# Eight modulation chunks go from the second mixer of a fused transformer kernel into its first feed-forward, and eight of the next batch take their place

## The chip, the cores and the metric

The kernel runs on one core of a Trainium2 chip. The metric is device time in microseconds (us) of one execution; the kernel before takes 2060.85 us (median of three runs, 2060.04 to 2062.87).

The engines are called by the names that the profile gives them: PE is the tensor engine (matmul), PEld its weight load, DVE the vector engine, ACT the scalar engine, POOL the general-purpose one, and SP the engine whose queue issues the weight transfers.

## The reference: two networks of two layers, with modulation

Each of four layers normalises its input, scales and shifts it, runs a mixer and a feed-forward (another scale and shift ahead of it), and gates both results. The shifts, scales and gates come from the "modulation": a vector of 1024 numbers times a weight of 1024 by 6144.

```
sh1, sc1, ga1, sh2, sc2, ga2 = split(silu(c) @ w_mod[l] + b_mod[l], 6)
u = (rmsnorm(x, g_mix) * (1 + sc1) + sh1) @ w_in            # then pooling, gated linear attention, attention
x = x + ga1 * (mixers(u) @ w_out)
x = x + ga2 * (square(relu((rmsnorm(x, g_mlp) * (1 + sc2) + sh2) @ w_up)) @ w_down)
```

The first network has two such layers over 256 tokens; its first layer also updates 256 context tokens, so that its feed-forward works on four tiles of 128 rows and the second layer's on two. The second network has two layers over the 256 tokens, with three kinds of attention (16 heads in all) and a gated feed-forward. Everything is float32; w_up is 1024 by 4096, w_down 4096 by 1024.

## The kernel before: stages, the ring of three slots, and who waits in what order

The stages follow one another: first network, layer 0 (in-projection, mixer, out-projection, feed-forward), layer 1 the same, then the second network's two layers.

**Weights.** Every weight comes in chunks of 2 MB or less (128 partitions by 4096 floats) into a `ring` of three slots, in the order of the list `LOADS`. SP issues them in that order. The transfer at place i goes into the slot of place i - 3 and is issued once PE has read that one: a wait on `slot_read` for a weight, on `m_filled` for a modulation chunk.

**Splits.** The large products run as three float32r products of high and low parts. So each weight chunk (not the modulation's) is split first: ACT copies the slot into an upper buffer (`upper`, two of them alternate; L1689 in the trace), DVE subtracts that from the slot to get the lower part (`lower`, L1059). Each engine's program is in order. In both, the call `split(after(key))`, which splits the chunk behind `key`, stands at the start of the phase in which PE works on `key`, ahead of that phase's evictions.

**The first feed-forward.** `layer1(l)` goes through four rounds q. A round has four phases, named here U0, U1, D0, D1: two chunks of w_up (four results m = 0 to 3 each, which land in the PSUM rings "v" and "a" in turn) and the two halves of w_down for this q (one result for each of four tiles t, all in the ring "v"). Rings "v" and "a" have two banks each. DVE empties "v" banks, ACT "a" banks. In the D phases DVE's order is, from `layer1`:

```
for half in range(2):
    split(after(("down1", l, 2 * q + half)))
    ...
    residual1(tiles1(l), half, gates, behind)
```

`residual1` empties tile t's bank by its first operation (params<-bank,GA). So PE can start tile t = 2 of a D phase only when DVE has done that phase's split and the first operation of tile 0.

**Modulation.** 48 chunks of 2 MB (`MODS`: 12 for each layer) are multiplied in five batches of 4, 16, 8, 12 and 8. `fill()` on PE does one chunk: 8 matmuls of 128 by 32 weights over 512 columns, into four column groups of one accumulating bank. Batch 1 is filled in the first network's mixer 0, batch 2 in its mixer 1, batch 3 in the second network's mixer 0 (four fills ahead of the attention units and one after every third unit), batch 4 in its mixer 1. After a batch, `sums` (ACT) and `mod_columns` (PE, DVE) make its columns.

**The second network's mixer.** 32 attention units: 16 over 128 keys (q = 0), then 16 over 256 keys. For each unit PE does scores, a transpose and values, pipelined over three steps.

Of the kernel before, what the change touches and what calls it, by code (L numbers as in the profile page):

```python
# [21 lines left out]
L = 2  # L22
# [4 lines left out]
F2 = 2816  # L27
# [21 lines left out]
HC2 = [(0, 8), (8, 15), (15, 22)]  # L49
# [16 lines left out]
def batch(b):  # L66

    at = sum(BATCHES[:b])
    return MODS[at:at + BATCHES[b]]
# [11 lines left out]
    return 2 if i == 0 else 1  # L81


def loads():

    out, mods = MODS[:NFIRST - 1] + [("in1", 0, 0)] + MODS[NFIRST - 1:NFIRST], MODS[NFIRST:]
    for n in (1, 2):
        for l in range(L):
            ins = [(f"in{n}", l, c) for c in range(len((CH1, CH2)[n - 1])) if (n, l, c) != (1, 0, 0)]
            early = len(ins) if n == 2 else 2 - (l == 0)  # L90
            out += ins[:early] + [(f"par{n}", l, 0)] + ins[early:]
            m = BATCHES[2 * n - 1 + l]
            out += mods[:m]
            mods = mods[m:]
            out += [(f"out{n}", l, h) for h in range(2)]
            if n == 1:
                for q in range(4):
                    out += [("up1", l, 2 * q + i) for i in range(2)] + [("down1", l, 2 * q + i) for i in range(2)]
            else:
                out += [("up2", l, c) for c in range(F2 // 256)]  # L100
                out += [("down2", l, c) for c in range(2 * len(HC2))]
    return out


# [51 lines left out]
def pairs1(l):  # L156

    return [(2 * s + q, hp, 256 * s) for s in range(2 if l < L - 1 else 1) for q in range(TS) for hp in range(4)]


def fills1(l):

    return BATCHES[l + 1]


UNITS2 = [(kind, h, q) for q in range(TS) for kind, n in (("fox", 4), ("moba", 4), ("mla", 8)) for h in range(n)]
# [17 lines left out]
def trunks(nc, a, out):  # L184
# [6 lines left out]
    with ctx:  # L191
# [289 lines left out]
        def _(pe):  # L481
# [272 lines left out]
            def attend(l, between=None):  # L754
                i, pairs = at1["step"], pairs1(l)
                at1["step"] += 1
                if i == 0:
                    done("a", mark["qT", l])
                    done("v", mark["kT", l])
                if i < len(pairs):  # L760
                    t, hp, k0 = pairs[i]
                    pe.wait_ge(s_emptied, at1["s"] + 2 * i)
                    for e in range(2):
                        mm(twin[:, e, 0:512 - k0], qT[64 * e:64 * e + 64, hp, t * P:(t + 1) * P],
                           kT[64 * e:64 * e + 64, hp // 2, k0:512], inc=s_filled if e == 1 else None)
                if between:
                    between()
                if 1 <= i <= len(pairs):
                    t, hp, k0 = pairs[i - 1]
                    n = (512 - k0) // P  # L770
                    pe.wait_ge(s_emptied, at1["s"] + 2 * i)
                    for e in range(2):
                        b, filled = take("a")
                        for c in range(n):
                            tr(b[:, c * P:(c + 1) * P], Pr[:, e, c * P:(c + 1) * P], filled if c == n - 1 else None)
                    mark["PT", l, i - 1] = k["a"]
                if 2 <= i <= len(pairs) + 1:
                    t, hp, k0 = pairs[i - 2]
                    n = (512 - k0) // P
                    done("a", mark["PT", l, i - 2])  # L780
                    b, filled = take("v")
                    for e in range(2):
                        contract(b[:, 64 * e:64 * e + 64], lambda c: PT[:, i % 2, e, c * P:(c + 1) * P],
                                 lambda c: u[:, k0 // P + c, AV + 64 * (hp // 2):AV + 64 * (hp // 2) + 64],
                                 filled if e == 1 else None, n)
                if i < fills1(l):
                    fill()

            def mixer1(l):
                at1["step"], at1["s"] = 0, k["s"]  # L790
                heads(l)
                decays(l)
                attend(l)
                gated_heads(l)
                states(l)
                attend(l)
                tiles = tiles1(l)
                logs(l, 0)
                for t in tiles:

                    def scores():
                        gated_scores(l, t)
                        if t + 1 in tiles:
                            logs(l, t + 1)
                    attend(l)
                    attend(l, scores)
                    attend(l, lambda: gated_values(l, t))
                pooling(l)
                attend(l)
                pooled(l)  # L810
                while at1["step"] < len(pairs1(l)) + 2:
                    attend(l)
                k["s"] += 2 * len(pairs1(l))
                mark["pv1", l] = k["v"]
                assert not due
                mod_columns(l + 1)

            def layer1(l):
                due.extend(batch(l + 1))
                normed([0, 1, 2, 3], 2 * l)  # L820
                last_c, w = -1, None
                for j, (c, t, lo, hi, r) in enumerate(in1_jobs(l)):
                    if c != last_c:
                        last_c, w = c, weights(("in1", l, c))
                    b, filled = take(r)
                    linear(b[:, 0:hi - lo], lambda i: [x[:, i, t * P:(t + 1) * P] for x in (actT_r, act_lo_r)],
                           lambda i: [x[:, i, lo:hi] for x in w], filled)
                    mark["job", l, j] = k["v"], k["a"]
                    beside_in1(l, j)
                through()  # L830
                mixer1(l)
# [19 lines left out]
                normed(tiles1(l), 2 * l + 1)  # L851
                n = P * len(tiles1(l))
                gates = gates_of(l)
                for q in range(4):
                    for c in (2 * q, 2 * q + 1):
                        w = weights(("up1", l, c))
                        for m in range(4):
                            b, filled = take("va"[m % 2])
                            linear(b[:, 0:n], lambda i: [x[:, i, m * P:(m + 1) * P] for x in w],
                                   lambda i: [x[:, i, 0:n] for x in (actT_r, act_lo_r)], filled)  # L860
                            if m % 2 == 1 and gates:
                                gate(l, 5, *gates.pop(0))
                    for half in range(2):
                        w = weights(("down1", l, 2 * q + half))
                        for t in tiles1(l):
                            b, filled = take("v")
                            for i in range(KT):
                                if t == 0 and half == 0:
                                    pe.wait_ge(hid_ready, nth(hid_ready))
                                three(b[:, :], [hid_hi[:, t, i, :], hid_lo_r[:, t, i, :]],  # L870
                                      [x[:, i, :] for x in w], i == 0, i == KT - 1, filled if i == KT - 1 else None)
                through()

            def layer2(l):
                due.extend(batch(L + l + 1))
                normed([0, 1], 2 * (L + l))
                for c, (c0, c1) in enumerate(CH2):
                    w = weights(("in2", l, c))
# [159 lines left out]
        def _(dve):  # L1038
# [342 lines left out]
            def mixer1(l):  # L1381
# [17 lines left out]
                while at1["step"] < len(pairs1(l)) + 2:  # L1399
                    attend(l)  # L1400
                nth(s_emptied, 2 * len(pairs1(l)))
                mod_columns(l + 1)

            def residual1(tiles, half, gates, behind=None):

# [10 lines left out]
            def layer1(l):  # L1416
# [6 lines left out]
                for j, (c, t, lo, hi, r) in enumerate(in1_jobs(l)):  # L1423
                    if c != last_c:
                        last_c = c
                        split(after(("in1", l, c)))
                    if r == "v":
                        b = filled()
                        c0 = CH1[c][0]
                        step(v.tensor_copy(u[:, t, c0 + lo:c0 + hi], b[:, 0:hi - lo]), v_emptied)  # L1430
                    beside_in1(l, j)
                if l == L - 1:
                    handed.append(("t5load",))
# [239 lines left out]
        def _(act):  # L1673
# [140 lines left out]
            def attend(l):  # L1814
# [8 lines left out]
                if i < len(pairs):  # L1823
                    k0 = pairs[i][2]
                    act.wait_ge(nm_ready, nth(nm_ready))
                    for e in range(2):
                        at = 2 * (i % 4) + e
                        step(f(Pr[:, e, 0:512 - k0], twin[:, e, 0:512 - k0], ACT.Exp, bias=nm[:, e:e + 1],
                               scale=0.125, accum_out=rsum[:, at:at + 1]), s_emptied)
                if i == fills1(l):  # L1830
                    sums(l + 1)

            def mixer1(l):
                at1["step"] = 0
# [22 lines left out]
            def layer1(l):  # L1857
# [7 lines left out]
                for j, (c, t, lo, hi, r) in enumerate(in1_jobs(l)):  # L1865
                    if c != last_c:
                        last_c = c
                        split(after(("in1", l, c)))
                    if r == "a":
                        b = filled()  # L1870
                        c0 = CH1[c][0]
                        step(f(u[:, t, c0 + lo:c0 + hi], b[:, 0:hi - lo], ACT.Copy), a_emptied)
                    beside_in1(l, j)
                mixer1(l)
                act.wait_ge(gla_ready, nth(gla_ready))
# [240 lines left out]
```

## Time and profile before

| what | value |
|---|---|
| median of 3 runs | 2060.85 us (2060.04 to 2062.87) |
| profiled execution | 2062.21 us, its span 2060.4 us |
| PE busy | 1817.9 us, 88% of the span |
| DVE busy | 1160.3 us, 56% |
| ACT busy | 691.5 us, 34% |
| transfers | 310.26 MB, mean 151 GB/s |

The span is what the profile's clock covers; the 1.8 us between it and the execution's own time lie around it. Shares are means over stages with different limits, and a matmul record overlaps the next, so the stretches have to be read one at a time. PEclk is the granted clock of PE as a share of 2.4 GHz; it takes two levels, 0.50 and 1.00.

### The profile page before, as it was taken

The numbers are of one execution on the slowest core, as the hardware profiler recorded it, in microseconds if no ns is written. First come the engines' busy times: TensorE is split into PE (matmuls) and PEld (weight loads), VectorE is DVE, ScalarE is ACT, GpSimd is POOL, SyncE is SP. The second block draws the span as 40 slices with busy tenths as digits, with TensorE's granted clock in tenths as the row PEclk, the third lists the DMA queues.
The fourth block names the chain that finished last, engine by engine and source line by source line (L and its number), as shares of the span: only waits on it lengthen the run. The fifth ranks groups of instructions, "written<-read, shape, count | busy, mean of one in ns | idle before, by whom it ended". The sixth has DMA issues, their size and how long they took to land.

```text
span 2060.4 us, 25840 instructions
## 1 busy us (share of the span) xinstructions
PE 1817.9 (88%) x10564; PEld 1460.7 (71%) x10564; DVE 1160.3 (56%) x1915; ACT 691.5 (34%) x883; POOL 116.5 (6%) x97
## 2 busy tenths in 40 slices
PE   5998987989999998979789979885999798859997
PEld 2775654768888887746579967444999684649996
DVE  2475455564454455654667664558665645486654
ACT  2423333241312223433343433342443233424431
POOL 1010002010000001100100000003000000030000
PEclk7998767999999999978899989887999999579999
DMA  8324455122322322344345536761564458215642
GB/s 317 122 83 164 164 205 184 41 103 82 110 94 82 121 66 95 130 164 164 113 167 181 204 131 227 273 239 50 176 198 162 154 213 298 70 49 177 198 163 89
DMA packets 172086, 310.26 MB, mean 151 GB/s; under 512 B 3232, under 2 KB 60576, under 8 KB 171328
## 3 DMA queue, kind: packets, MB, share of 16 engines
q1 hardware_dynamic: 168304, 295.03, 41.3%
q10 hardware_dynamic: 3376, 12.01, 1.7%
q8 instruction: 84, 1.38, 0.3%
q0 software_dynamic: 288, 1.57, 0.2%
q14 instruction: 34, 0.28, 0.0%
HBM read 306.50 MB, written 2.10 MB: 150 GB/s over the span
## 4 chain that ended last, share of the span: by engine, by line
PE 70%; DVE 17%; issue 5%; ACT 5%; DMA 2%; POOL 1%; DVEq 0%; ACTq 0%; SPq 0%; POOLq 0%
PE bank L503 52%; PE twin L503 14%; DVE arena L1059 4%; PE bank L512 4%; DVE ring_r L1059 3%; ACT arena L1689 2%; ACT arena_r L1689 2%; DMA ring<-in_w_mod 1%; DVE arena L1624 1%; DVE arena_r L1059 1%; POOL rs L1982 1%; DVE params L1059 1%; DMA ring<-in_w_in 1%; DVE params L1489 1%; DVE arena L1139 1%
## 5 line engine op out<-in xcount | busy, mean ns | idle before, releaser
L503 PE MATMUL bank<-arena_r 128*128 128x512 f32 (+2 forms) x2016 | 665.5, 374 | 4.7 <-DVE params L1505 4.4
L1059 DVE TENSOR_TENSOR ring_r<-ring,arena_r 128x4096 fp32r<-128x4096 f32 (+5 forms) x90 | 380.2, 4225 | 242.2 <-ACT arena_r L1689 242.1
L503 PEld LDWEIGHTS bank<-arena_r 128*128 128x128 f32 x2016 | 385.1, 191 | 74.1 <-DVE params L1505 5.1
L1689 ACT ACTIVATE arena_r<-ring 128x4096 fp32r<-128x4096 f32 (+5 forms) x92 | 322.6, 3507 | 339.4 <-PE bank L503 294.0
L503 PE MATMUL bank<-arena_r,actT_r 128*128 128x512 f32 (+5 forms) x768 | 267.5, 388 | 27.8 <-DVE ring_r L1059 17.4
L1689 ACT ACTIVATE arena<-bank 128x256 f32<-128x256 f32 (+6 forms) x236 | 109.0, 462 | 521.9 <-PE bank L503 411.9
L503 PE MATMUL twin<-actT_r,arena_r 128*128 128x256 f32 x1408 | 255.2, 284 | 0.5 <-DVE actT_r L1059 0.4
L503 PEld LDWEIGHTS twin<-actT_r,arena_r 128*128 128x128 f32 x1408 | 220.6, 193 | 1.0 <-DVE actT_r L1059 0.9
L503 PE MATMUL bank<-ring_r,arena_r 128*128 128x512 f32 x560 | 219.2, 391 | 0.0
L503 PE MATMUL bank<-ring_r,actT_r 128*128 128x512 f32 (+5 forms) x576 | 216.0, 375 | 0.0
L503 PE MATMUL twin<-actT_r,ring_r 128*128 128x256 f32 x704 | 199.6, 284 | 0.0
L503 PEld LDWEIGHTS bank<-arena_r,actT_r 128*128 128x128 f32 x768 | 150.7, 196 | 65.1 <-DVE ring_r L1059 19.9
L512 PE MATMUL bank<-cons,arena 128*128 128x128 f32 (+3 forms) x472 | 95.8, 345 | 99.0 <-DVE arena L1624 36.0
L503 PE MATMUL bank<-actT_r,arena_r 128*128 128x512 f32 (+1 forms) x512 | 174.4, 341 | 2.4 <-issue 2.1
L503 PE MATMUL bank<-actT_r,ring_r 128*128 128x512 f32 (+1 forms) x512 | 172.1, 336 | 0.0
L512 PEld LDWEIGHTS bank<-cons,arena 128*128 128x128 f32 (+3 forms) x472 | 70.3, 172 | 130.8 <-DVE arena L1624 36.3
L503 PE MATMUL bank<-arena 128*128 128x64 f32 (+5 forms) x1416 | 145.3, 288 | 10.9 <-DVE arena L1059 9.0
L503 PEld LDWEIGHTS bank<-arena 128*128 128x128 f32 (+5 forms) x1416 | 125.9, 188 | 39.4 <-DVE arena L1059 15.5
L1982 POOL TENSOR_TENSOR rs<-ms,neghalf 128x1 f32<-128x1 f32 (+5 forms) x40 | 43.6, 1090 | 1828.1 <-DVE ms L1073 958.1
L503 PE MATMUL bank<-ring,cpad 128*32 128x512 f32 x768 | 119.4, 751 | 21.0 <-DMA ring<-in_w_mod 21.0
L503 PEld LDWEIGHTS twin<-actT_r,ring_r 128*128 128x128 f32 x704 | 135.7, 193 | 0.0
L503 PEld LDWEIGHTS bank<-ring_r,actT_r 128*128 128x128 f32 x576 | 114.0, 198 | 18.8 <-issue 2.0
(165 smaller groups left out, 1804.4 us busy)
## 6 DMA issues: line engine op xcount, KB each, us to landing
ring<-in_w_mod SPq DMA_DIRECT2D x24, 2048.0 KB, 8.2
ring<-in_w_ada SPq DMA_DIRECT2D x24, 2048.0 KB, 8.0
ring<-in_w_gate_up SPq DMA_DIRECT2D x44, 1024.0 KB, 7.4
ring<-in_w_down SPq DMA_DIRECT2D x20, 2048.0 KB, 7.9
ring<-in_w_up SPq DMA_DIRECT2D x16, 2048.0 KB, 7.8
ring<-in_w_out SPq DMA_DIRECT2D x8, 2048.0 KB, 8.1
ring<-in_w_down SPq DMA_DIRECT2D x8, 1792.0 KB, 7.5
ring<-in_w_in SPq DMA_DIRECT2D x6, 2048.0 KB, 8.9
```

The source lines that it names most:

```text
L503: ins = nc.tensor.matmul(out_, lhsT, rhs, start=start, stop=stop)
L512: ins = nc.tensor.transpose(out_, in_, ident[0:n, 0:n])
L1059: return v.tensor_tensor(o, x, y, op)
L1139: step(v.tensor_scalar(lo[:, ft, S * s:S * s + S], b[:, S * s:S * s + S], modT[:, 1, ft, s:s + 1], modT[:, 0, ft, s:s + 1], ALU.mult, ALU. ...
L1489: step(v.tensor_tensor_reduce(out=o, in0=src, in1=src, scale=1.0, scalar=0.0, op0=ALU.mult, op1=ALU.add, accum_out=ss[:, at:at + 1]))
L1624: step(v.scalar_tensor_tensor(out=x, in0=x, scalar=rs[:, 2 * g + t:2 * g + t + 1], in1=par2("g_group")[:, c0:c1], op0=ALU.mult, op1=ALU.mult),
L1689: return nc.scalar.activation(o, x, func, **kw)
L1982: nc.gpsimd.tensor_tensor(rs[:, at:at + n], ms[:, at:at + n], neghalf[:, at:at + n], ALU.pow)\
```

## The change

Batch 2 (eight chunks) is filled in the first network's feed-forward 0: one fill behind U1 and one behind D1 of each round. Its columns are made in the next in-projection. The first network's mixer 1 now fills eight chunks of batch 3, the second network's mixer 0 only the last four of it, all ahead of the attention units. `LOADS` is written accordingly; within a round the order is up, up, chunk, down, chunk, down.

```
+BESIDE1 = [16, 8]
+BESIDE2 = [4, 8]
+UP_FILLS = [8, 0]
...
+    for l in range(L):
+        ins = [("in1", l, c) for c in range(len(CH1)) if (l, c) != (0, 0)]
+        early = 2 - (l == 0)
+        out += ins[:early] + [("par1", l, 0)] + ins[early:] + take(BESIDE1[l])
+        out += [("out1", l, h) for h in range(2)]
+        for q in range(4):
+            m = UP_FILLS[l] // 8
+            out += [("up1", l, 2 * q + i) for i in range(2)] + take(m)
+            out += [("down1", l, 2 * q)] + take(m) + [("down1", l, 2 * q + 1)]
...
+                    if l == 1 and j == 1:
+                        mod_columns(2)
...
+                if l == 0:
+                    due.extend(batch(2))
                 for q in range(4):
                     for c in (2 * q, 2 * q + 1):
...
+                    if l == 0:
+                        fill()
                     for half in range(2):
...
+                    if l == 0:
+                        fill()
                 through()
...
             def layer2(l):
-                due.extend(batch(L + l + 1))
+                if l > 0:
+                    due.extend(batch(L + l + 1))
```

SP's queue at the first network's feed-forward 0, rounds 0 and 1 (in_w_mod are modulation chunks). Before:

```order
L456 DMA ring<-in_w_out 128x8x512 x2
L459 DMA ring<-in_w_up 128x8x512 x2
L468 DMA ring<-in_w_down 128x8x512 x2
L459 DMA ring<-in_w_up 128x8x512 x2
L468 DMA ring<-in_w_down 128x8x512 x2
```

The same place after the change:

```order
L463 DMA ring<-in_w_out 128x8x512 x2
L466 DMA ring<-in_w_up 128x8x512 x2
L454 DMA ring<-in_w_mod 128x8x512
L475 DMA ring<-in_w_down 128x8x512
L454 DMA ring<-in_w_mod 128x8x512
L475 DMA ring<-in_w_down 128x8x512
L466 DMA ring<-in_w_up 128x8x512 x2
L454 DMA ring<-in_w_mod 128x8x512
L475 DMA ring<-in_w_down 128x8x512
L454 DMA ring<-in_w_mod 128x8x512
L475 DMA ring<-in_w_down 128x8x512
```

A round's four transfers have become six, and two of the places that a later weight has to wait for are now modulation chunks.

PE at the end of U1 in round 0 (the row with cons is a gate's matmul). Before:

```order
L503 MATMUL bank<-arena_r 128x512
L503 MATMUL bank<-actT_r,ring_r 128x512
L503 MATMUL bank<-part_sums,cons 128x512
L503 MATMUL bank<-arena_r 128x512
L503 MATMUL bank<-ring_r,arena_r 128x512
```

After:

```order
L510 MATMUL bank<-arena_r 128x512
L510 MATMUL bank<-actT_r,ring_r 128x512
L510 MATMUL bank<-part_sums,cons 128x512
L510 MATMUL bank<-ring,cpad 32x512 x8
L510 MATMUL bank<-arena_r 128x512
L510 MATMUL bank<-ring_r,arena_r 128x512
```

The eight matmuls of a fill (ring,cpad) stand between the last product of U1 and the first of D0; another eight stand behind D1's last.

PE among the attention units of the second network's mixer 0 (twin: scores; cons,arena: transpose; 128x64: values). Before:

```order
L503 MATMUL bank<-arena 128x64
L503 MATMUL bank<-ring,cpad 32x512 x8
L503 MATMUL twin<-arena 128x128
L512 MATMUL bank<-cons,arena 128x128
L503 MATMUL bank<-arena 128x64
```

After:

```order
L510 MATMUL bank<-arena 128x64
L510 MATMUL twin<-arena 128x128
L519 MATMUL bank<-cons,arena 128x128
L510 MATMUL bank<-arena 128x64
L510 MATMUL twin<-arena 128x128
```

No fill is left between units.

## Rows read from the trace of the kernel before

**Rows 1.** Stretches of the first feed-forward: start:end, length, busy times, PEclk, transfers.
```profile
606.90:650.50 43.60, 43.60 (x194) 36.12 (x193) 20.95 (x21) 13.11 (x14) 0.00 (x0) 1.00 0.28 98
```

**Rows 2.** Chain that ended last, in order of time: start, us, what.
```profile
563.07 3.64 ACT arena_r L1689
...
650.52 3.64 ACT arena_r L1689
...
654.26 4.43 DVE ring_r L1059
...
658.71 0.70 DVE params L1059
...
659.46 30.68 PE bank L503 x134
```

**Rows 3.** ACT and SP in order of time, the same round (start, us).
```profile
648.57 0.60 ACT L1689 ACTIVATE arena<-bank 128x512 f32<-128x512 f32 x1 [8.95 <-PE bank L503]
...
670.99 3.63 ACT L1689 ACTIVATE arena_r<-ring 128x4096 fp32r<-128x4096 f32 x1 [16.83 <-PE bank L503]
...
648.73 22.54 SPq L459 DMA_DIRECT2D ring<-in_w_up  x2
```

**Rows 4.** Transfers: KB each, us to landing; a stretch, last column GB/s.
```profile
ring<-in_w_up SPq DMA_DIRECT2D x1, 2048.0 KB, 7.8
...
652.00:652.50 0.50, 0.50 (x4) 0.42 (x3) 0.00 (x0) 0.50 (x1) 0.00 (x0) 1.00 1.02 393
...
ring<-in_w_in SPq DMA_DIRECT2D x2, 1152.0 KB, 8.3
```

**Rows 5.** PE weight loads, 430 to 780 us: busy, mean ns, idle before.
```profile
L503 PEld LDWEIGHTS bank<-arena_r 128*128 128x128 f32 x762 | 143.0, 188 | 32.1 <-DVE params L1059 1.6 <-issue 1.0
```

**Rows 6.** PE in order of time: a fill, and restarts after idle time.
```profile
242.24 1.92 PE L503 MATMUL bank<-ring,cpad 128*32 128x512 f32 x16
...
364.89 0.79 PE L503 MATMUL bank<-arena_r,actT_r 128*128 128x512 f32 x1 [10.29 <-DVE ring_r L1059]
...
878.90 1.97 PE L512 MATMUL bank<-cons,arena 128*128 128x128 f32 x8 [5.59 <-DVE arena L1059]
```

**Rows 7.** Stretches around two of those restarts (columns as in rows 1).
```profile
370.00:371.00 1.00, 1.00 (x4) 0.77 (x4) 1.00 (x1) 0.00 (x0) 0.00 (x0) 0.59 0.00 0
...
876.00:878.00 2.00, 0.00 (x0) 0.00 (x0) 1.83 (x6) 0.00 (x0) 0.00 (x0) 0.50 0.00 0
882.00:884.00 2.00, 2.00 (x27) 1.83 (x24) 0.84 (x2) 0.00 (x0) 0.00 (x0) 0.80 1.04 407
```

**Rows 8.** PE in order of time, second network's mixer 0 (before).
```profile
1314.30 0.68 PE L503 MATMUL twin<-arena 66*128 66x128 f32 x4 [0.79 <-issue]
...
1351.27 0.65 PE L503 MATMUL twin<-arena 66*128 66x256 f32 x2
...
1364.23 0.70 PE L503 MATMUL twin<-arena 64*128 64x256 f32 x2
...
1368.83 1.92 PE L503 MATMUL bank<-ring,cpad 128*32 128x512 f32 x16
...
1384.80 1.97 PE L503 MATMUL bank<-arena 128*128 128x64 f32 x8
```

**Rows 9.** PE in order of time, second network's mixer 1.
```profile
1742.38 0.48 PE L503 MATMUL twin<-arena 64*128 64x128 f32 x2
...
1745.85 1.92 PE L503 MATMUL bank<-ring,cpad 128*32 128x512 f32 x16
...
1756.42 0.54 PE L503 MATMUL twin<-arena 96*128 96x128 f32 x2
...
1758.09 1.17 PE L503 MATMUL twin<-arena 66*128 66x256 f32 x2
...
1796.06 1.90 PE L503 MATMUL bank<-arena 128*128 128x64 f32 x8
```

**Rows 10.** A stretch of mixer 1 without fills (columns as in rows 1).
```profile
1776.20:1798.00 21.80, 21.41 (x84) 18.54 (x83) 9.54 (x46) 9.61 (x29) 0.00 (x0) 0.50 0.00 1
```

More of the change, by code:

```diff
@@ L81, in vectors, with take @@
     return 2 if i == 0 else 1
+BESIDE1 = [16, 8]
+BESIDE2 = [4, 8]
+UP_FILLS = [8, 0]
 def loads():
     out, mods = MODS[:NFIRST - 1] + [("in1", 0, 0)] + MODS[NFIRST - 1:NFIRST], MODS[NFIRST:]
[L87 to L101, printed above, removed]
+    def take(m):
+        got = mods[:m]
+        del mods[:m]
+        return got
+    for l in range(L):
[7 more added lines that the diff above has]
+            out += [("down1", l, 2 * q)] + take(m) + [("down1", l, 2 * q + 1)]
+    for l in range(L):
+        ins = [("in2", l, c) for c in range(len(CH2))]
+        out += ins + [("par2", l, 0)] + take(BESIDE2[l])
+        out += [("out2", l, h) for h in range(2)]
+        out += [("up2", l, c) for c in range(F2 // 256)]
+        out += [("down2", l, c) for c in range(2 * len(HC2))]
+    assert not mods
     return out
@@ L158, in pairs1 @@
     return [(2 * s + q, hp, 256 * s) for s in range(2 if l < L - 1 else 1) for q in range(TS) for hp in range(4)]
-def fills1(l):
-    return BATCHES[l + 1]
 UNITS2 = [(kind, h, q) for q in range(TS) for kind, n in (("fox", 4), ("moba", 4), ("mla", 8)) for h in range(n)]
@@ L785, in attend @@
                                  filled if e == 1 else None, n)
-                if i < fills1(l):
+                if i < BESIDE1[l]:
                     fill()
@@ L814, in mixer1 @@
                 mark["pv1", l] = k["v"]
-                assert not due
-                mod_columns(l + 1)
+                if l == 0:
+                    assert not due
+                    mod_columns(1)
             def layer1(l):
-                due.extend(batch(l + 1))
+                due.extend(batch(1 if l == 0 else 3))
                 normed([0, 1, 2, 3], 2 * l)
@@ L871, in layer1 @@
                                       [x[:, i, :] for x in w], i == 0, i == KT - 1, filled if i == KT - 1 else None)
+                    if l == 0:
+                        fill()
                 through()
             def layer2(l):
-                due.extend(batch(L + l + 1))
+                if l > 0:
+                    due.extend(batch(L + l + 1))
                 normed([0, 1], 2 * (L + l))
@@ L1401, in mixer1 @@
                 nth(s_emptied, 2 * len(pairs1(l)))
-                mod_columns(l + 1)
+                if l == 0:
+                    mod_columns(1)
             def residual1(tiles, half, gates, behind=None):
@@ L1430, in layer1 @@
                         step(v.tensor_copy(u[:, t, c0 + lo:c0 + hi], b[:, 0:hi - lo]), v_emptied)
+                    if l == 1 and j == 1:
+                        mod_columns(2)
                     beside_in1(l, j)
@@ L1829, in attend @@
                                scale=0.125, accum_out=rsum[:, at:at + 1]), s_emptied)
-                if i == fills1(l):
-                    sums(l + 1)
+                if l == 0 and i == BESIDE1[l]:
+                    sums(1)
             def mixer1(l):
@@ L1872, in layer1 @@
                         step(f(u[:, t, c0 + lo:c0 + hi], b[:, 0:hi - lo], ACT.Copy), a_emptied)
+                    if l == 1 and j == 0:
+                        sums(2)
                     beside_in1(l, j)
```

## The prediction

> **What bounds the kernel now.** I read the busy times first, then the stretches of the first network's feed-forward 0 (430 to 780 us) and the chain of work through it. There PE never rests: 43.60 us busy of 43.60, at the full level, with DVE at 20.95 and ACT at 13.11 [rows 1]. Even there the chain does not stay on PE. Once a round it leaves PE for ACT's split (650.52, 3.64 us), DVE's split (654.26, 4.43), DVE's first operation on tile 0 (658.71, 0.70) and comes back to PE at 659.46 [rows 2]. That is PE waiting for a bank of ring "v" to start tile 2 of D0. The rounds are 650.52 - 563.07 = 87.45 us apart [rows 2], so a phase is 21.86 us and a tile 5.46. D0 starts about 648.6, when ACT gets U1's last bank [rows 3], so PE wants tile 2 at 648.6 + 10.9 = 659.5. It gets it at 659.46: the splits have **no slack in D0**. PE's weight loads waited only 1.6 us in all for "DVE params" in 350 us [rows 5]. In D1 the split starts at 670.99 [rows 3], some 0.4 us after the phase's start rather than 1.9, so about 1.5 us are spare. Whatever makes a D phase's split start later comes out as PE idle time, one for one beyond that.
>
> What the split waits for is a slot that has landed. Before, the transfer for the next phase is issued a whole phase early: SP issues w_up chunks at 648.73 and, 22 us on, at the start of D1 [rows 3]; it lands in 7.8 us [rows 4] and then waits for the splits.
>
> **Part 1: the ring loses its lead.** With the chunks in `LOADS` a round is up, up, chunk, down, chunk', down, and place i takes the slot of place i - 3:
> - D1's weight waits for the chunk that PE fills at the end of U1, so it is issued when D0 starts. SP issued the second chunk of the round just ahead of it (its slot is U1's).
> - The next U0's weight takes D0's slot: issued when D1 starts.
> - The next U1's takes chunk', filled behind D1: issued when U0 starts. D0's takes U0's slot: issued when U1 starts.
>
> So each weight is issued at the start of the very phase in which it is to be split, 22 us later than before.
>
> *U phases.* The splits end at 0.35 + 7.8 + 3.64 + 4.43 = 16.2 us of 21.9 [rows 2, 4], so the next weight is there. PE fills four banks in a U phase, two of each ring, and takes the first again only at 21.9; DVE has emptied it by about 17. No wait. The evictions that piled up behind the split (DVE some 7 us of them in a phase) end before D0 needs them.
>
> *D1 phases.* PE starts the phase, SP issues after 0.35 us, landing at 8.15. From the landing to PE's start of tile 2 it takes 659.46 - 650.52 = 8.94 [rows 2]: 17.1. PE wanted it at 10.9. **Wait 6.2 us**, three times. In the last round the next weight is the in-projection's small chunk (1152 KB, 8.3 us to landing [rows 4], 9/16 of the split, so 2.0 + 2.5 + 0.9): 8.65 + 5.4 = 14.1, wait 3.2.
>
> *D0 phases.* The same, but D1's transfer is issued 1.8 us behind the chunk's. 2.1 MB at 393 GB/s take 5.3 us [rows 4], so the second of the two lands 7.8 + 5.3 - 1.8 = 11.3 us after its own issue, an estimate; 7.8 is the bound if the first one does not hold it up. Wait 0.1 + 11.3 + 8.94 - 10.9 = **9.4 us** (lower bound 5.9), four times.
>
> The Trainium skill bears on that choice ("DMA: Bandwidth & Descriptors", "Queues, rings and completion order"): on each DMA engine descriptors are consumed in ring order, though a later one may finish before an earlier one. By the first half D1's weight comes behind the chunk; by the second it need not, and the four waits would be 14 us less in sum. I keep the sum at the later landing, since the rate row gives no room for two transfers in 7.8 us.
>
> Sum of waits: 4 x 9.4 + 3 x 6.2 + 3.2 = 59.4, less the 1.6 there now: **+57.8 us**.
>
> **Part 2: the clock.** After 10.29 us idle PE restarted at 364.89 at the half level [rows 6] and rose between 370 and 371 [rows 7]: 5.7 us at half, 2.85 lost. After 5.59 us idle it restarted at 878.90 [rows 6] at 0.50 and rose at about 882.8 [rows 7]: 3.9 us, 1.95 lost. So a wait of 6 or 9 us costs about 2.4 more; 7 x 2.4 = **+16.8 us** (from 0, if short gaps among dense matmuls don't lower it, to 7 x 2.85 = 20). The last D1 wait (3.2) I count at nothing. The Trainium skill ("TensorE: Matmul & The Clock Gate", "HAM oscillation — how this bites in real kernels") says that the tile behind every wait for data starts throttled and pays half of that time; that would make it eight times, 2.4 us more.
>
> **Part 3: the fills.** A fill takes 1.92 us at the full level [rows 6]. In the feed-forward PE has nothing else to hide it: 7 x 1.92 = **+13.4 us**. The eighth stands behind the last D1, where PE waits for the next norm anyway; without that cover it costs 1.9.
>
> **Part 4: what the second network's mixer 0 gives back.** Its units run from 1314.30 to 1384.80, 70.5 us: the 16 units of q = 0 up to 1351.27 (37.0 with five fills in them), those of q = 1 33.5 [rows 8]. The mixer after it shows units without fills: from 1758.09 to 1796.06, 38.0 us for q = 1 [rows 9], all at the half level [rows 10]. For q = 0 one such unit is 1758.09 - 1756.42 = 1.67 us [rows 9]; 14 of them and 4.5 us for the first two give 27.9. Sum 65.9: **4.6 us less**. If the clock stayed full: three units of q = 0 take 1745.85 - 1742.38 = 3.47 [rows 9], three of q = 1 1368.83 - 1364.23 = 4.60 [rows 8]; 4.5 + 14 x 1.16 + 16 x 1.53 + 1.1 for the columns = 46.3, or 24.2 less. At the other end, nothing. I take 4.6, because the fill-free stretch at hand is at half.
>
> **Part 5: moves at no cost.** The first network's mixer 1 fills eight chunks as before, of the same shape and at the same places. Batch 2's columns (about 1 us of PE, a 0.6 us copy, two short DVE operations) move from that mixer's end, where PE waits for DVE, into the in-projection, where PE is busy: within 1 us either way. There ACT's `sums` could wait for the last fill; it is long done, as ACT first has the norm. In the feed-forward SP is in order, but a chunk is never waited for by PE: it lands more than a phase ahead of its fill.
>
> **Sum.** 57.8 + 16.8 + 13.4 - 4.6 = +83.4. The profiled execution took 2062.21 us for a span of 2060.4, so 2145.6 for one like it; the median of the runs is 1.4 lower, so **2144 us**, 4.0% slower.
>
> **The rivals.**
> - *The waits do not come* (0.06): the landed weight would have to be there when the D phase starts. Then only fills and relief count, 13.4 - 4.6 = +8.8: 2070 us. Against it: the slots' order in SP's queue allows no earlier issue, and the chain shows no slack. For it: nothing in the trace but that D1 has 1.5 us spare.
> - *Faster, by the second network's mixer* (0.03): its units at the full level without fills, 24.2 us less. This alone decides once the feed-forward costs under 24.2 us. The fills there are 13.4, so all waits together would have to stay under 10.8 (1.4 for each D phase); then the time is 2060.85 + 13.4 - 24.2 = 2050 us. The half level in the fill-free stretch speaks against it.
> - *The clock does not come back inside a D phase* (0.06): tiles 2 and 3 at half throughout cost 10.9 in place of 2.4, seven times, +60: 2204 us. Against it: dense matmuls brought the level back in 5.7 us at 370.
> - *The feed-forward is paid for, and the change buys the mixer at the full level as well* (0.10): 2144 - 19.6 = 2124 us.
>
> **How the numbers follow.** My forecast (0.75): 2144, its own range 2126 to 2158 (D1's landing at 7.8 takes 14 off, no drop of the clock 17; 3 to 14 above it for a longer half level or waits that I did not see in the U phases). Over all cases 2118 to 2160 leaves out the first two rivals, the third, and a tail. A measurement of this kernel tells some 0.2% from no change. Faster 0.03, same 0.02 (the first rival with more relief), slower 0.95.
>
> **What the changed profile would show.** PE idle about 9 us once in each D0 and 6 in each D1, released by DVE's params<-bank,GA; ACT's splits ahead of them released by a transfer and not by PE; SP's waits for a down weight ending with a fill; U phases without PE idle; rounds of 87.45 + 9.4 + 6.2 + 4.8 + 3.8 = 112 us; the half level for some 5 us behind each wait; fills of 1.92 us; the second network's mixer 0 at 66 us, at 0.50. I am wrong if D1's weight lands before D0 starts, if DVE empties tile 0 ahead of the split, or if PE stays at the full level through the waits.

## The result and the profile after

The changed kernel takes **2150.23 us** (median of four runs, 2145.18 to 2151.83) against 2060.44 before: ratio 1.0429, 95% interval 1.041 to 1.0448. The forecast was 2144, range 2118 to 2160. The profiled execution took 2149.57 us, its span 2147.7, 87.3 more than the span before.

The page after, parts 1 and 4 (busy time of each engine; the chain by engine):

```profile
PE 1842.4 (86%) x10564; PEld 1486.3 (69%) x10564; DVE 1160.3 (54%) x1915; ACT 691.4 (32%) x883; POOL 116.9 (5%) x97
...
PE 66%; DVE 17%; DMA 6%; ACT 5%; issue 5%; POOL 1%; DVEq 0%; ACTq 0%; SPq 0%; POOLq 0%
```

The same instructions with the same DVE and ACT work; PE is busy 24.5 us longer, the rest is idle time. Transfers have 6% of the chain; before they had 2%. What PE waited for between 430 and 920 us (in total, times, longest):

```profile
PE bank L510 <- DVE params L1076: 63.5, 8, 12.1
```

Before, PE's weight loads had 1.6 us of this wait [rows 5], and its matmuls had no row of it. PE in order of time, its restarts in rounds 0 and 1 and the last round (start, us, idle before and what ended it), and a fill:

```profile
468.25 1.92 PE L510 MATMUL bank<-ring,cpad 128*32 128x512 f32 x16
...
492.74 0.80 PE L510 MATMUL bank<-arena_r 128*128 128x512 f32 x1 [11.45 <-DVE params L1076]
...
523.44 0.79 PE L510 MATMUL bank<-arena_r 128*128 128x512 f32 x1 [6.26 <-DVE params L1076]
...
607.71 0.80 PE L510 MATMUL bank<-arena_r 128*128 128x512 f32 x1 [12.10 <-DVE params L1076]
...
638.87 0.80 PE L510 MATMUL bank<-arena_r 128*128 128x512 f32 x1 [6.21 <-DVE params L1076]
...
834.61 0.80 PE L510 MATMUL bank<-arena_r 128*128 128x512 f32 x1 [10.32 <-DVE params L1076]
...
859.46 0.50 PE L510 MATMUL bank<-arena_r 128*128 128x512 f32 x1 [0.69 <-DVE params L1076]
```

One wait in each D0 (11.45, 12.10, 10.29, 10.32) and one in each D1 (6.26, 6.21, 6.16, 0.69), each ended by DVE's first operation on tile 0. The chain through round 1 says what is behind them. It answers to [rows 2], where it went from ACT's split to DVE's without a transfer:

```profile
584.53 14.19 DMA ring<-in_w_down
...
598.79 3.63 ACT arena_r L1709
...
602.51 4.44 DVE ring_r L1076
...
606.97 0.70 DVE params L1076
...
607.71 14.31 PE bank L510 x49
...
622.04 7.83 DMA ring<-in_w_up
...
629.94 3.63 ACT arena_r L1709
```

D1's weight is issued at 584.53, as D0 starts, and lands 14.2 us later; the two splits follow and then the bank. The up weight is issued at 622.04, as D1 starts, and lands in 7.8 us. The transfers of that stretch (582 to 600 us; KB, us to landing):

```profile
ring<-in_w_mod SPq DMA_DIRECT2D x1, 2048.0 KB, 9.8
ring<-in_w_down SPq DMA_DIRECT2D x1, 2048.0 KB, 14.2
```

In this round the chunk ahead took longer as well, 9.8 us where a transfer alone takes 7.8. In the other rounds it did not: it landed after 7.7, 7.9 and 8.0 us, and the weight behind it after 13.5, 12.4 and 12.4. The same rows of round 2 (698 to 714 us; in_w_ada are the second network's modulation chunks):

```profile
ring<-in_w_ada SPq DMA_DIRECT2D x1, 2048.0 KB, 7.9
ring<-in_w_down SPq DMA_DIRECT2D x1, 2048.0 KB, 12.4
```

The granted clock around the first restart (the last three columns are PEclk, transfer share, GB/s):

```profile
492.00:493.00 1.00, 0.26 (x1) 0.26 (x2) 0.97 (x2) 0.00 (x0) 0.00 (x0) 0.50 0.00 0
497.00:498.00 1.00, 1.00 (x4) 0.77 (x4) 0.00 (x0) 0.00 (x0) 0.00 (x0) 0.59 0.00 0
498.00:499.00 1.00, 1.00 (x6) 0.82 (x5) 0.00 (x0) 0.00 (x0) 0.00 (x0) 1.00 0.00 0
```

PE restarted at the half level and rose at about 497.8, 5.1 us later. Over the seven long waits such stretches are 5.1, 5.1, 6.2, 5.7, 4.8, 5.1 and 4.5 us: 36.5 at half, 18.2 us lost.

Where the 87.3 us lie, by restarts of PE that both traces have:

| stretch | before | after | difference |
|---|---|---|---|
| up to the first out-projection's start | 364.89 | 359.75 | -5.1 |
| out-projection and feed-forward 0 | 419.46 | 516.48 | +97.0 |
| in-projection 1 | 94.55 | 98.25 | +3.7 |
| first network's mixer 1 | 125.73 | 123.12 | -2.6 |
| out-projection and feed-forward 1 | 230.42 | 230.37 | -0.1 |
| second network's in-projection and mixer 0 | 169.69 | 162.51 | -7.2 |
| the rest | 655.66 | 657.22 | +1.6 |

The first row is a stretch in which nothing was changed; it shows how far two executions drift apart. Its mean granted clock is 0.84 after and 0.81 before.

The units of the second network's mixer 0, after (answers to [rows 8]):

```profile
1409.64 0.68 PE L510 MATMUL twin<-arena 66*128 66x128 f32 x4 [0.79 <-issue]
...
1432.98 1.17 PE L510 MATMUL twin<-arena 66*128 66x256 f32 x2
...
1470.59 1.91 PE L510 MATMUL bank<-arena 128*128 128x64 f32 x8
```

They take 60.95 us instead of 70.5: 23.3 for q = 0 (37.0 before), 37.6 for q = 1 (33.5 before). From 1422 us on they are at the half level (0.62 on average in the 12.4 us before that):

```profile
1422.00:1434.90 12.90, 12.90 (x46) 10.13 (x46) 8.15 (x45) 6.67 (x27) 0.00 (x0) 0.50 0.00 1
1455.00:1472.60 17.60, 17.16 (x68) 14.87 (x67) 7.51 (x36) 7.84 (x24) 0.00 (x0) 0.50 0.00 1
```

### The profile page after: what moved, and what is told of

Its sections match the earlier page's. It is cut to its first block, busy times and chain, and to the rows that moved or that the text cites. A ratio compares the mean times of both kernels' runs of the same rounds, so it can differ in the third digit from the quotient of the medians.

```text
span 2147.7 us, 25840 instructions
## 1 busy us (share of the span) xinstructions
PE 1842.4 (86%) x10564; PEld 1486.3 (69%) x10564; DVE 1160.3 (54%) x1915; ACT 691.4 (32%) x883; POOL 116.9 (5%) x97
## 4 chain that ended last, share of the span: by engine, by line
PE 66%; DVE 17%; DMA 6%; ACT 5%; issue 5%; POOL 1%; DVEq 0%; ACTq 0%; SPq 0%; POOLq 0%
PE bank L510 48%; PE twin L510 14%; DVE arena L1076 4%; DVE ring_r L1076 4%; PE bank L519 4%; ACT arena_r L1709 3%; DMA ring<-in_w_down 2%; ACT arena L1709 2%; DMA ring<-in_w_mod 1%; DVE arena L1644 1%; DMA ring<-in_w_up 1%; POOL rs L2004 1%; DVE params L1076 1%; DVE arena_r L1076 1%; DVE params L1509 1%
## 5 line engine op out<-in xcount | busy, mean ns | idle before, releaser
L510 PE MATMUL bank<-arena_r 128*128 128x512 f32 (+2 forms) x2016 | 679.7, 381 | 67.8 <-DVE params L1076 63.5
L510 PEld LDWEIGHTS bank<-arena_r 128*128 128x128 f32 x2016 | 394.1, 196 | 145.3 <-DVE params L1076 66.9
L510 PE MATMUL bank<-ring_r,arena_r 128*128 128x512 f32 x560 | 226.1, 404 | 0.0
L519 PE MATMUL bank<-cons,arena 128*128 128x128 f32 (+3 forms) x472 | 100.9, 357 | 93.7 <-DVE arena L1644 36.0
L510 PE MATMUL bank<-arena 128*128 128x64 f32 (+5 forms) x1416 | 150.0, 294 | 10.6 <-DVE arena L1076 9.1
L510 PEld LDWEIGHTS bank<-arena 128*128 128x128 f32 (+5 forms) x1416 | 132.9, 196 | 36.2 <-DVE arena L1076 15.7
L510 PEld LDWEIGHTS bank<-ring_r,arena_r 128*128 128x128 f32 x560 | 110.3, 197 | 23.6 <-issue 1.0
```

The lines of the kernel that those rows point to most:

```text
L510: ins = nc.tensor.matmul(out_, lhsT, rhs, start=start, stop=stop)
L519: ins = nc.tensor.transpose(out_, in_, ident[0:n, 0:n])
```

## The experiments

Runs of the kernel before lay between 2053.8 and 2067.8 us in these sessions, so single executions differ by more than the effects of a few us below; the ratios are medians over several.

**1 and 2. One chunk a round, listed early or late.** The kernel before, with four chunks of batch 2 filled in feed-forward 0 and four left in mixer 1. The two kernels have the same transfers and matmuls; they differ in the chunk's place in the list and behind which U phase it is filled.

```
 early:
+                    out += [("up1", l, 2 * q)] + extra + [("up1", l, 2 * q + 1)]
+                    out += [("down1", l, 2 * q + i) for i in range(2)]
...
+                        if l == 0 and c == 2 * q + 0:
+                            fill()
 late:
+                    out += [("up1", l, 2 * q + i) for i in range(2)] + extra
+                    out += [("down1", l, 2 * q + i) for i in range(2)]
...
+                        if l == 0 and c == 2 * q + 1:
+                            fill()
```

> The kernel before, with four of the eight chunks of batch 2 filled in the first network's feed-forward 0, one a round, behind U0; the round's transfers are up, chunk, up, down, down. Every D phase's next weight then takes a slot that is free a phase early. Ring theory (waits come from the lost lead of D phases alone): no PE wait in a D phase beyond the 0.4 us of before, so only 4 x 1.92 = 7.7 us of fills, less up to 3 in the mixer: 2064 to 2069. Rival (chunks in the feed-forward cost by themselves, through shared transfers or the clock): half of what the change costs there, 2100 or more.

> The same as one chunk a round behind U0, but the chunk is listed behind both up weights and filled behind U1: the same transfers, matmuls and sizes, another order. D1's weight now takes U1's slot and is issued as D0 starts, with nothing ahead of it. Ring theory: one wait a round, in D0, of 6.2 us and not 10 to 12 since the transfer is alone, and about 2.6 us at the half level behind it: 4 x 8.8 = 35 us above the early order, 2099 to 2105. Rival (the order does not matter): within 3 us of the early order.

Early: 2071.58 us (ratio 1.0059, 1.0037 to 1.0081). Late: 2099.92 (1.0203, 1.0173 to 1.0232). The order alone is worth 28 us. Late, PE's waits between 400 and 900 us have this row; early, no such row is among the five largest, of which the last is 1.6 us:

```profile
PE bank L505 <- DVE params L1066: 22.2, 4, 6.4
```

From the out-projection's restart to the norm behind the feed-forward the early kernel takes 427.96 us, 8.5 more than before (four fills are 7.7), the late one 458.25. The difference, 30.3, is 22.2 of waits and 8.1 more. That fits the half level behind the four waits: it lasts 5.3, 6.2, 3.0 and 2.9 us, half of which is 8.7, and the early kernel has none of it there. The early median is 2.6 above my range; its profile has 5.2 of its 12.3 us behind 1411 us, where nothing differs, so at least that part is not the ring.

**3. Fills without transfers.** The changed kernel; the feed-forward's eight chunks are left out of the list and the fills read a constant block (these chunks' modulation is not computed).

```
-            out += [("down1", l, 2 * q)] + take(m) + [("down1", l, 2 * q + 1)]
+            take(2 * m)
+            out += [("down1", l, 2 * q)] + [("down1", l, 2 * q + 1)]
...
+                else:
+                    w = bc(cons[:, 0:MODC], 1, KT)
```

> The changed kernel with the eight fills of the feed-forward in place, but their transfers left out and the matmuls fed from a constant block of the same size (so these eight chunks' modulation is not computed). The ring is as before the change. Ring theory: 2060.4 + 13.4 for fills - 9.6 of the later mixer = 2064, no PE wait in D phases. Rival (PE's extra work or its effect on the clock is the cost): near 2150.

2071.55 us (1.004, 1.0021 to 1.006; runs 2060.93 to 2073.81). From 480 to 790 us PE is busy for all of the 310 us, at the full level. Some 79 of the 90 us need the transfers in the ring; PE's own work for the fills makes no wait. The median is 7.5 above the 2064 that I expected. The profiled execution (2066.21) has 5.3 of excess in the in-projection that makes batch 2's columns (99.88 for 94.55 before); the rest is not placed.

**4. The same transfers, narrow fills.** The changed kernel, each fill of the feed-forward over 32 of 512 columns (the rest of these chunks' modulation is left out).

```
-                    mm(MB[g:g + 32, :], c[:, i, :], w[:, i, :], at == 0 and i < 4,
+                    mm(MB[g:g + 32, 0:cols_], c[:, i, :], w[:, i, 0:cols_], at == 0 and i < 4,
...
-                        fill()
+                        fill(32)
```

> The changed kernel with all transfers kept, but each fill of the feed-forward works on 32 of 512 columns (the rest of these chunks' modulation is left out). Ring theory: the waits stay as they are, 63 us and 18 us at the half level behind them; only the fills shrink from 1.92 to about 0.5 us: 2138 to 2142. Rival (the fills bring the clock down or make the waits): most of the 90 us goes.

2142.44 us (1.0391, 1.0372 to 1.0409), 8 us less than the changed kernel and 0.4 above my range. The waits are all there:

```profile
PE bank L510 <- DVE params L1076: 67.5, 8, 12.3
```

So the waits come with the transfers, whatever the fills do.

**5. Evict before the split.** The changed kernel, all transfers and fills kept; in layer 0's D phases DVE empties tiles 0 and 1 first.

```
-                        split(after(("down1", l, 2 * q + half)))
+                        early = tiles1(l)[:2] if l == 0 else []
+                        residual1(early, half, gates, behind)
+                        split(after(("down1", l, 2 * q + half)))
-                        residual1(tiles1(l), half, gates, behind)
+                        residual1([t for t in tiles1(l) if t not in early], half, gates, behind)
```

> The changed kernel, all transfers and fills kept; in layer 0's D phases DVE empties tiles 0 and 1 ahead of its split instead of behind it. If the waits are PE waiting for a bank of ring v behind a late split, they go: the weight itself is ready at 21 to 22 us in D0 and 17 us in D1 of a 21.9 us phase, so at most 1 or 2 us a round are left: 2064 to 2072. Rival (PE lacks the weight itself, or the transfers slow it): a good part of the 63 us of waits stays, over 2100.

2074.06 us (1.0067, 1.0043 to 1.0091). The weights are as late as before this edit (in the first two rounds D1's lands 13.6 and 12.3 us after its issue), and the waits are gone, and with them the half level:

```profile
480.00:790.00 310.00, 309.28 (x1405) 247.34 (x1404) 141.67 (x138) 74.02 (x54) 1.10 (x2) 1.00 0.38 135
```

Of the feed-forward's 97.0 us 14.2 are left, which is seven fills and 0.8. It was PE's bank behind DVE's split, not the weight itself. The median is 2 above my range; here too the in-projection behind the feed-forward is longer than before, 100.90 us for 94.55.

**6. The same edit on the kernel before,** a control.

> The kernel before with the same reordering of DVE (tiles 0 and 1 emptied ahead of the split in layer 0's D phases). Control: its D0 waits sum to 1.6 us, so 0 to 2 us faster, within what can be told from no change.

2056.88 us (0.9977, 0.9965 to 0.9989), 5 faster, where I expected 0 to 2. The profile has only 0.8 us of it in the out-projection and feed-forward 0 (418.67 against 419.46); the first network's mixer 1 is 2.0 shorter (123.72 against 125.73) though nothing in it was touched. What moves there was not tested. This is the only kernel here that computes everything and is faster than both.

**7. The down weight ahead of the second chunk.** The changed kernel, PE's program unchanged; only the list differs.

```
-            out += [("down1", l, 2 * q)] + take(m) + [("down1", l, 2 * q + 1)]
+            out += [("down1", l, 2 * q), ("down1", l, 2 * q + 1)] + take(m)
```

> The changed kernel with each round's second chunk listed behind both down weights instead of between them; PE's program is unchanged. D1's weight then takes U1's slot, is issued as the first fill starts and has no transfer ahead of it. If the chunk ahead is what made D0's waits 10.3 to 12.1 us (and 12.4 to 14.2 us to landing), they fall to the 4.8 to 6.4 us of the late order with one chunk a round; D1's stay at 6.2: about 22 us less than the changed kernel, 2126 to 2131. Rival (the landing is slow in itself in D0): 2145 to 2152.

2124.62 us (1.0313, 1.0291 to 1.0334). PE's restarts in the first round and all such waits:

```profile
489.83 0.80 PE L510 MATMUL bank<-arena_r 128*128 128x512 f32 x1 [4.84 <-DVE params L1076]
...
520.47 0.79 PE L510 MATMUL bank<-arena_r 128*128 128x512 f32 x1 [6.10 <-DVE params L1076]
...
PE bank L510 <- DVE params L1076: 38.3, 8, 6.2
```

D0's waits fall from 10.3 to 12.1 us to 4.8; D1's stay. The weight now lands 7.8 us after its issue, and the issue is 0.9 us earlier (1.1 us behind the fill's start in round 1, where it was 2.0). The two make 7.3 us in round 1, as the wait does (12.10 to 4.81). So the chunk ahead in the queue, and the later issue with it, cost 25 us. The median is 1.4 below my range.

**8. The relief alone.** The kernel before without the eight chunks among the second network's units (left out altogether: their modulation is not computed).

```
-            out += mods[:m]
+            out += mods[:4] if (n, l) == (2, 0) else mods[:m]
...
-                due.extend(batch(L + l + 1))
+                due.extend(batch(L + l + 1)[:4] if l == 0 else batch(L + l + 1))
```

> The kernel before with the eight chunks among the second network's units left out, transfers and matmuls (their modulation is not computed). If the relief is what the two traces say, 9.6 us: 2051. By the prediction's term 4.6: 2056. If the clock then stays full, 24: 2036.

2053.31 us (0.996, 0.9947 to 0.9974): 8.6 us less, next to the 9.6 of the two traces and not to my 4.6, and far from 24.

**9. Those eight fills without their transfers.** As experiment 8, but the fills stay and read a constant block (their modulation is not computed).

```
-            out += mods[:m]
+            out += mods[:4] if (n, l) == (2, 0) else mods[:m]
...
+                else:
+                    w = bc(cons[:, 0:MODC], 1, KT)
```

> The kernel before with the eight fills among the second network's units fed from a constant block, without their transfers (their modulation is not computed). If PE's own time for a fill is what they cost there, 2060 as before; if the transfers alone slow the units, 2051.

2061.44 us (0.9999, 0.9988 to 1.0009). The eight fills take as long with no data under way, each within 0.01 us of its time before:

```profile
1323.68 3.35 PE L503 MATMUL bank<-cons,cpad 128*32 128x512 f32 x16
```

In that mixer a chunk costs PE time, not transfers.

**10. Fills in idle gaps.** The kernel before with batches of 4, 16, 10, 10, 8: one fill at the end of each feed-forward of the first network, nine in its mixer 1, nine in the second network's mixer 0.

```
-BATCHES = [NFIRST, 16, 8, 12, 8]
+BATCHES = [NFIRST, 16, 10, 10, 8]
...
+            if (n, l) in ((1, 1), (2, 0)):
+                ins, mods, early = ins[:1] + mods[:1] + ins[1:], mods[1:], early + 1
...
                 through()
+                due.extend(batch(l + 2))
+                fill()
```

> The kernel before with batches of 4, 16, 10, 10 and 8: one fill each in the idle gaps at the end of the first network's two feed-forwards (4.5 and 13.0 us of PE idle time), listed so that no D phase's weight loses its slot, one more in its mixer 1, three fewer among the second network's units. Relief 3 x 1.2 = 3.6 us, less 1.9 for the fill in mixer 1: 2058 to 2061, within what can be told. Rival (the clock's level moves more than that): several us either way.

2069.57 us (1.0048, 1.003 to 1.0066), 10 slower: missed. The gap behind feed-forward 1 shrinks from 13.00 to 11.14 us, but this new wait appears in the in-projection behind it:

```profile
1271.93 0.78 PE L505 MATMUL bank<-arena_r,actT_r 128*128 128x488 f32 x1 [5.68 <-DVE ring_r L1065]
```

The chain behind it is the one of the D phases: a weight issued as its phase starts, then ACT's split and DVE's.

```profile
1255.94 8.07 DMA ring<-in_w_in
```

The chunk took a slot ahead of short phases, and I had counted the lead in the feed-forward alone. The wait is 5.7 us, but the profiled execution is the shortest of the six (2065.20), so the 10 us of the median are not accounted for by it; the rest stays open.

**11. Experiments 10 and 6 together.**

> The same with layer 0's D phases emptied ahead of the split, which alone took 5 us off the kernel before (2056.9). If the two add up: 2054 to 2057, faster than both kernels.

2065.54 us (1.0034, 1.0023 to 1.0045). The edit of experiment 6 takes 4 us off here too; the wait at 1271 stays (5.89), so it is not faster than before.

## Why the prediction was right, point by point

**The place and the cause** held, and so did the rounds' length in the main: 114.3, 115.8 and 112.9 us from fill to fill for 112. The waits sit at tile 2 of the D phases, behind ACT's and DVE's splits and a transfer issued as the phase starts. Experiments 1 and 2 (order alone, 28 us), 3 (no transfers, no waits), 4 (waits without the fills' work) and 5 (same weights, another order on DVE, no waits) each tell it from the rivals. U phases had no such waits.

**D1's waits**, forecast 6.2 three times: 6.26, 6.21, 6.16. The last one, forecast 3.2, was 0.69: the small in-projection chunk landed 5.67 us after its issue, where I had taken 8.3 from a row that holds an issue at the start of the program.

**D0's waits**, forecast 9.4: 10.29 to 12.10, the term sized too low. I had taken the weight's issue to be 1.8 us behind the chunk's; SP issued them at 583.62 and 584.53, 0.9 apart: the chunk's issue came 1.1 us behind the start of the fill (582.55) and not at it. By my own sum that is 12.2 to landing and a wait of 10.3. Two rounds have just that (12.4; 10.29 and 10.32), the first two have more (13.5 and 14.2; 11.45 and 12.10), and why these landed later still is open. Experiment 7 shows that the chunk ahead stands behind it. The Trainium skill's rule on ring order ("DMA: Bandwidth & Descriptors", "Queues, rings and completion order") is that descriptors are taken in order though a later one may finish first; here the chunk landed first in all four rounds, 5.3 to 6.7 us ahead of the weight.

**The sum of the waits** came out at 63.5 for 59.4. **The clock**: 18.2 for 16.8, and seven times as forecast. That it was seven and not eight is luck: I had counted a last wait of 3.2 us at nothing, the wait was 0.69 us, and the level stayed at 1.00. What 3.2 us would have done is not shown.

**The fills** cost 1.92 us each at the full level. Experiment 5 leaves 14.2 us for the seven of them (forecast 13.4). The eighth is not free: PE's idle time in front of the norm's matmuls fell only from 4.50 to 3.73 us, so 1.1 of its 1.9 us were not covered.

**The relief** was sized too low: 9.6 in the traces and 8.6 in experiment 8 for 4.6. The clock was judged rightly (0.50 from 1422 us on), and q = 1 took 37.6 us for 38.0. The row chosen for a unit of q = 0 was off: 1758.09 - 1756.42 = 1.67 us is the step into the first longer unit. In the new trace such units follow one another at 1.45 us (1430.04, 1431.49), and all of q = 0 took 23.3 for 27.9. The stage as a whole is only 7.2 shorter, since the in-projection ahead, whose work is unchanged, is 2.4 longer up to its first fill (51.52 for 49.11 us, at a granted clock of 0.91 for 0.97).

**The moves at no cost**: the in-projection that got batch 2's columns is 3.7 us longer, not within 1. PE's rows there show the columns and the wait behind them:

```profile
891.88 0.96 PE L510 MATMUL bank<-cons,part_sums 128*128 128x16 f32 x8
...
894.05 0.28 PE L510 MATMUL bank<-arena_r,actT_r 128*128 128x32 f32 x1 [1.21 <-DVE arena L1448]
```

These are 2.2 of it. The rest fits the clock: the 20 us from 892 have a mean granted clock of 0.74, and 0.83 at the same distance from the restart before (800 to 820 us), which is 1.8 us. The term was sized too low in experiments 3 and 5 as well (5.3 and 6.3 us). The mixer that lost them is 2.6 shorter, but so it is by 2.0 in experiment 6, where they stayed; so nothing can be said of that.

Together, measured less forecast: waits +5.7 against the net 57.8 (PE's own row has nothing of them before), clock +1.4, relief -5.0, columns +3.7, what is left in the feed-forward +1.9 (the eighth fill and 0.8), the second network's in-projection +2.4, and stretches with unchanged work -6.2. That is 3.9 us between the spans, and 6 between the median and the forecast. It is so close partly by luck: errors of both signs cancelled, and the drift of unchanged stretches is as large as what is left.

## What to carry to other kernels

In a ring of few slots, list who frees each new item's slot and when: a small extra item takes a later one's lead, and the order of the list can cost more than the item. Then look at what an in-order engine does behind its wait for that item; emptying the accumulators first hid the same late weight altogether. Extra matmuls belong where the matrix engine is idle only if their slot is not missed by the stage behind.

## What the runs showed of the hardware that I had not expected

Two transfers of 2 MB issued 0.9 us apart, where one alone takes 7.8 us to landing: the second landed after 12.4 to 14.2 us, the first after 7.7 to 8.0 in three rounds and 9.8 in one.

A longer wait of PE was not followed by a longer stretch at the half level: 12.10 us by 6.2, 10.32 by 4.5, 6.21 by 5.7, and in experiment 2 6.40 by 3.0.

A fill of eight matmuls, 1.92 us at the full level, took 3.2 to 3.6 us in six of its eight places among the units, with its transfer and without it (experiment 9). The granted clock was 0.50 to 0.58 during these fills and 0.90 to 0.99 over the units between them. Taking all eight away left the units at 0.52 over their 61 us, and was still faster by 8.6 us.
